# While x arrives: products with its high part ahead of those with its low part, weight pieces of two, two and four blocks, and the fourth x tile loaded sooner in halves

### Which function is being tuned?

```python
def reference(x, norm_mix_g, w_in, ...):
    h = x
    xn = rms_norm(h, norm_mix_g)
    proj = xn @ w_in      # split into q, k, v, iq, ik, iw, ch, cb, cc, gates
    attn = sparse_attention(q, k, v, iq, ik, iw)      # top 256 keys of each query by indexer score
    branch_a = attn @ w_attn_out
    branch_c = (cb * causal_dwconv(cc * ch, conv_w)) @ w_conv_out
    h = h + (g_a * branch_a + g_c * branch_c) @ w_o
    up = causal_dwconv(rms_norm(h, norm_ffn_g) @ w_up, ffn_conv_w)
    gt, val = split(up)
    h = h + (silu(gt) * val) @ w_down
    return rms_norm(h, norm_final_g)
```

### What was edited?

The first two weights come in pieces of two, two and four blocks in place of four and four, the second pieces ahead of the third x tile and the third pieces behind the fourth. The fourth x tile is loaded in halves. A tile's products are split into those with its high part (w_hi x_hi, w_lo x_hi), which wait for ScalarE alone, and those with its low part (w_hi x_lo); for tiles 1 to 6 those of "ik" with the low part come behind those of "k" with the high part. Squares and their additions begin one tile later, so that four squares and four additions are left behind the last tile in place of three. Four warm-up products run in place of five, and of the top-k rounds one more is left behind the halo mask (16 rounds ahead of it in place of 17), and two run before 18.

```diff
@@ -81,7 +81,7 @@
 
 DOWN_PARTS = {"dn_a": slice(0, HALF), "dn_b": slice(HALF, HALF + 256), "dn_c": slice(HALF + 256, D)}
 LAST_DOWN = 4
-HALVED_X = 3
+HALVED_X = 4
 EARLY_TILES = DOWN_PARTS["dn_c"].start // P
 EARLY_DOWN = 6
 
@@ -92,9 +92,9 @@
 
 
 
-EARLY_HALVES = [(C_IK, 0), (C_KEY[0], 0), (C_IK, 1), (C_KEY[0], 1)]
+EARLY_PIECES = [(c, n) for n in range(3) for c in (C_IK, C_KEY[0])]
 WHOLE = [c for c in SPLIT if c not in (C_IK, C_KEY[0])]
-HALF_BLOCKS = [slice(0, 4), slice(4, 8)]
+PIECE_BLOCKS = [slice(0, 2), slice(2, 4), slice(4, 8)]
 
 
 def lo_engine(c):
@@ -338,7 +338,7 @@
         gfin_in, res_in = sem("gfin_in"), sem("res_in")
         iw_in = sem("iw_in")
         x_loaded = {(d, n): sem(f"x_loaded{d}_{n}") for d in range(DT) for n in range(2 if d < HALVED_X else 1)}
-        early_loaded = {x: sem(f"early_loaded{x[0]}_{x[1]}") for x in EARLY_HALVES}
+        early_loaded = {x: sem(f"early_loaded{x[0]}_{x[1]}") for x in EARLY_PIECES}
         w_loaded = {a: sem(f"w_loaded{a}") for a in sorted(set(SLOT.values()))}
         w_hi_done = sem("w_hi_done")
         early_hi, early_lo = sem("early_hi"), sem("early_lo")
@@ -405,7 +405,7 @@
 
         def wait_early_low(eng, c, half):
 
-            eng.wait_ge(early_lo, EARLY_HALVES.index((c, half)) + 1)
+            eng.wait_ge(early_lo, EARLY_PIECES.index((c, half)) + 1)
 
         def wait_loaded(eng, c):
 
@@ -479,8 +479,8 @@
                     wait_output(sp, BEFORE[c])
                 sp.dma_start(w_raw[s][:].rearrange("p a b -> p (a b)"), wts[c]).then_inc(w_loaded[s], 16)
 
-            def load_half(c, n):
-                s, b = SLOT[c], HALF_BLOCKS[n]
+            def load_piece(c, n):
+                s, b = SLOT[c], PIECE_BLOCKS[n]
                 sp.dma_start(w_raw[s][:, b].rearrange("p a b -> p (a b)"),
                              wts[c][:, b.start * P:b.stop * P]).then_inc(early_loaded[c, n], 16)
 
@@ -488,14 +488,17 @@
                 for n, cols in enumerate(input_loads(d)):
                     sp.dma_start(x_in[:, d, cols], xT[d][:, cols]).then_inc(x_loaded[d, n], 16)
 
-            load_half(C_IK, 0)
+            load_piece(C_IK, 0)
             load_x(0)
-            load_half(C_KEY[0], 0)
+            load_piece(C_KEY[0], 0)
             load_x(1)
+            load_piece(C_IK, 1)
+            load_piece(C_KEY[0], 1)
             load_x(2)
-            load_half(C_IK, 1)
-            load_half(C_KEY[0], 1)
-            for d in range(3, DT):
+            load_x(3)
+            load_piece(C_IK, 2)
+            load_piece(C_KEY[0], 2)
+            for d in range(4, DT):
                 load_x(d)
             sp.dma_start(iw_raw[:].rearrange("p a b -> p (a b)"), iw_dram).then_inc(iw_in, 16)
             for p in range(HT):
@@ -577,15 +580,25 @@
                                  xg_lo[:, k, cols], k == 0, k == DT - 1)
                 return last
 
-            def first_products(name, c, k, gained=None):
+            def with_high(name, c, k, gained=None):
+
+
 
                 for n, cols in enumerate(input_steps(0) if gained and k == 0 else HALVES):
                     if gained and n < len(input_steps(k)):
-
+                        pe.wait_ge(gained_hi, gained + n)
+                    out = psum(name)[:, cols]
+                    T.matmul(out, w_hi[SLOT[c]][:, k], xg_hi[:, k, cols], start=k == 0 and cols.start % HALF == 0,
+                             stop=False)
+                    T.matmul(out, w_lo[SLOT[c]][:, k], xg_hi[:, k, cols], start=False, stop=False)
+
+            def with_low(name, c, k, gained=None):
+
+                for n, cols in enumerate(input_steps(0) if gained and k == 0 else HALVES):
+                    if gained and n < len(input_steps(k)):
                         pe.wait_ge(gained_lo, gained + n)
-
-                    last = three(psum(name)[:, cols], w_hi[SLOT[c]][:, k], w_lo[SLOT[c]][:, k], xg_hi[:, k, cols],
-                                 xg_lo[:, k, cols], k == 0 and cols.start % HALF == 0, k == DT - 1)
+                    last = T.matmul(psum(name)[:, cols], w_hi[SLOT[c]][:, k], xg_lo[:, k, cols], start=False,
+                                    stop=k == DT - 1)
                 if k == DT - 1:
                     ends(last, name)
 
@@ -597,16 +610,23 @@
                 T.matmul(psum("ssq")[:, 0:P], warm[:, 0:P], warm[:, 0:P], start=True, stop=True)
 
             wait_x(pe, 0, HALVES[0])
-            for n in range(5):
+            for n in range(4):
                 T.matmul(psum("ssq")[:, 0:2 * NQ], warm[:, 0:P], warm[:], start=True, stop=True)
 
+            first_blocks = [b.start for b in PIECE_BLOCKS]
             for k in range(DT):
-                if k % 4 == 0:
-                    wait_early_low(pe, C_IK, k // 4)
-                first_products("ik", C_IK, k, sum(len(input_steps(d)) for d in range(k)) + 1)
-                if k % 4 == 0:
-                    wait_early_low(pe, C_KEY[0], k // 4)
-                first_products(("k", 0), C_KEY[0], k)
+                gained = sum(len(input_steps(d)) for d in range(k)) + 1
+                if k in first_blocks:
+                    wait_early_low(pe, C_IK, first_blocks.index(k))
+                with_high("ik", C_IK, k, gained)
+                if k in (0, DT - 1):
+                    with_low("ik", C_IK, k, gained)
+                if k in first_blocks:
+                    wait_early_low(pe, C_KEY[0], first_blocks.index(k))
+                with_high(("k", 0), C_KEY[0], k)
+                if k not in (0, DT - 1):
+                    with_low("ik", C_IK, k, gained)
+                with_low(("k", 0), C_KEY[0], k)
 
             def token_squares():
 
@@ -944,10 +964,10 @@
                     A.copy(w_hi[SLOT[n]][:], w_raw[SLOT[n]][:]).then_inc(w_hi_done, 1)
                     split[0] += 1
 
-            def hi_half(c, n):
+            def hi_piece(c, n):
 
                 act.wait_ge(early_loaded[c, n], 16)
-                b = HALF_BLOCKS[n]
+                b = PIECE_BLOCKS[n]
                 A.copy(w_hi[SLOT[c]][:, b], w_raw[SLOT[c]][:, b]).then_inc(early_hi, 1)
 
             def sqrt(dst, src):
@@ -957,7 +977,7 @@
             act.dma_start(gain[:], gain_dram).then_inc(gain_in, 16)
             act.wait_ge(ones_set, 2)
             A.activation(small[:, 40:41], ones[:, 0:1], ACT.Sqrt).then_inc(table_ready, 1)
-            hi_half(C_IK, 0)
+            hi_piece(C_IK, 0)
             act.wait_ge(gain_in, 16)
 
             def square(d):
@@ -970,15 +990,15 @@
                     A.activation(xg_hi[:, d, cols], x_in[:, d, cols], ACT.Copy,
                                  scale=gain[:, d:d + 1]).then_inc(gained_hi, 1)
                 if d == 0:
-                    hi_half(C_KEY[0], 0)
-                if d == 2:
-                    hi_half(C_IK, 1)
-                    hi_half(C_KEY[0], 1)
-                if d >= 3:
-                    square(d - 3)
+                    hi_piece(C_KEY[0], 0)
+                if d in (1, 3):
+                    hi_piece(C_IK, (d + 1) // 2)
+                    hi_piece(C_KEY[0], (d + 1) // 2)
+                if d >= 4:
+                    square(d - 4)
             act.wait_ge(iw_in, 16)
             A.copy(iw_st[:, :, 0:ROW], iw_raw[:]).then_inc(iw_hi_done, 1)
-            for d in range(DT - 3, DT):
+            for d in range(DT - 4, DT):
                 square(d)
 
             wait_output(act, "ik")
@@ -1437,9 +1457,9 @@
                         low_part(dve, WHOLE[low[0]])
                     low[0] += 1
 
-            def lo_half(c, n):
-                dve.wait_ge(early_hi, EARLY_HALVES.index((c, n)) + 1)
-                s, b = SLOT[c], HALF_BLOCKS[n]
+            def lo_piece(c, n):
+                dve.wait_ge(early_hi, EARLY_PIECES.index((c, n)) + 1)
+                s, b = SLOT[c], PIECE_BLOCKS[n]
                 V.tensor_tensor(w_lo[s][:, b], w_raw[s][:, b], w_hi[s][:, b].bitcast(f32),
                                 ALU.subtract).then_inc(early_lo, 1)
 
@@ -1452,7 +1472,7 @@
                 step(newton, V.tensor_scalar(t, t, -0.5, 1.5, ALU.mult, ALU.add))
 
 
-            lo_half(C_IK, 0)
+            lo_piece(C_IK, 0)
             dve.wait_ge(gain_in, 16)
             gained = 0
 
@@ -1469,15 +1489,15 @@
                                            xg_hi[:, d, cols].bitcast(f32),
                                            ALU.mult, ALU.subtract).then_inc(gained_lo, 1)
                 if d == 0:
-                    lo_half(C_KEY[0], 0)
-                if d == 2:
-                    lo_half(C_IK, 1)
-                    lo_half(C_KEY[0], 1)
-                if d >= 4:
-                    add_square(d - 3)
+                    lo_piece(C_KEY[0], 0)
+                if d in (1, 3):
+                    lo_piece(C_IK, (d + 1) // 2)
+                    lo_piece(C_KEY[0], (d + 1) // 2)
+                if d >= 5:
+                    add_square(d - 4)
             V.tensor_tensor(xo[:], x_in[:, :, OWN:S], gain[:].unsqueeze(2).to_broadcast([P, DT, NT]),
```

(8 more changed lines are left out.)

### Where does the old version spend its time?

One profiled execution on the slowest core, in us unless ns is written; L12 is line 12 of the kernel. 1 busy time (PEld: TensorE's weight loads), 2 busy tenths in 40 slices (PEclk: granted clock), 3 DMA queues, 4 the chain that ended last, 5 costly groups with the idle time before them and its releaser, 6 DMA issues.

```text
span 357.9 us, 6309 instructions; the slowest of 8 cores (356.6 to 357.9 us)
## 1 busy us (share of the span) xinstructions
PE 347.0 (97%) x2498; PEld 321.6 (90%) x2498; DVE 281.0 (79%) x519; ACT 157.6 (44%) x242; POOL 106.1 (30%) x89
## 2 busy tenths in 40 slices
PE   8899999999999999999999999999999999999993
PEld 7688867789999998999988999999999999999983
DVE  2699689999999998999848884315777887886964
ACT  4796564532573227200488871133101122316932
POOL 0000102699799907700480000023002222220000
PEclk9999999999999999999999999999999999999999
DMA  7995430376999944033369425899999999679921
GB/s 157 349 328 180 144 118 3 117 224 196 293 298 335 324 191 171 2 117 117 119 197 297 136 80 161 241 341 327 309 312 326 347 333 329 212 211 274 318 80 60
DMA packets 23845, 77.61 MB, mean 217 GB/s; under 512 B 2812, under 2 KB 4612, under 8 KB 23688
## 3 DMA queue, kind: packets, MB, share of 16 engines
q1 hardware_dynamic: 22340, 73.78, 65.1%
q10 hardware_dynamic: 1476, 3.43, 3.3%
HBM read 74.29 MB, written 0.54 MB: 209 GB/s over the span
## 4 chain that ended last, share of the span: by engine, by line
PE 59%; DVE 28%; ACT 4%; DMA 3%; issue 2%; POOL 2%; SPq 1%; DVEq 0%; ACTq 0%; POOLq 0%
PE pair L564 32%; PE pair L554 7%; PE pair L555 7%; PE pair L556 7%; DVE score L1549 7%; DVE top L1548 7%; DMA x_in<-xT_dram 3%; DVE score L1535 3%; DVE rank_out L1564 2%; DVE tie_out L1568 2%; DVE rank_out L1566 2%; PE pair L831 2%; POOL v_st L1394 2%; PE pair L818 1%; SPq L489 1%
## 5 line engine op out<-in xcount | busy, mean ns | idle before, releaser
L564 PE MATMUL pair<-hg,w_raw 128*128 128x130 f32 x704 | 79.1, 274 | 0.0
L564 PEld LDWEIGHTS pair<-hg,w_raw 128*128 128x128 f32 x704 | 78.9, 190 | 0.0
L564 PE MATMUL pair<-xo,w_raw 128*128 128x130 f32 (+1 forms) x576 | 67.2, 276 | 0.5 <-ACT v_st L1149 0.5
L564 PEld LDWEIGHTS pair<-xo,w_raw 128*128 128x128 f32 x576 | 65.8, 191 | 1.3 <-ACT v_st L1149 1.0
L433 POOL TENSOR_TENSOR w_lo<-w_raw,w_hi 128x1024 fp32r<-128x1024 f32 x10 | 23.6, 2366 | 66.3 <-ACT w_hi L944 66.3
L1548 DVE MAX8 top<-score 128x8 f32<-128x1024 f32 x32 | 39.3, 1227 | 1.0
L1549 DVE MATCH_REPLACE8 score<-top,score 128x1024 f32<-128x1024 f32 x32 | 38.7, 1209 | 0.0
L554 PE MATMUL pair<-xg,w_hi 128*128 128x512 f32 (+1 forms) x81 | 32.4, 400 | 2.1 <-DVE w_lo L1443 1.2
L555 PE MATMUL pair<-xg,w_hi 128*128 128x512 f32 (+1 forms) x81 | 31.4, 387 | 0.0
L556 PE MATMUL pair<-xg,w_lo 128*128 128x512 f32 (+1 forms) x81 | 31.4, 387 | 0.0
L944 ACT CAST w_hi<-w_raw 128x1024 fp32r<-128x1024 f32 x29 | 29.5, 1047 | 2.8 <-DMA w_raw<-wts_dram 2.8
(11 more groups left out here) (252 smaller groups left out, 644.2 us busy)
## 6 DMA issues: line engine op xcount, KB each, us to landing
w_raw<-wts_dram SPq DMA_DIRECT2D x125, 512.0 KB, 8.0
x_in<-xT_dram SPq DMA_DIRECT2D x5, 512.0 KB, 10.7
k_st<-k_lo ACTq DMA_DIRECT2D x8, 256.0 KB, 5.8
x_in<-xT_dram SPq DMA_DIRECT2D x6, 256.0 KB, 7.9
w_raw<-wts_dram SPq DMA_DIRECT2D x4, 256.0 KB, 7.4
s_bc<-hs_dram ACTq DMA_DIRECT2D x1, 1024.0 KB, 4.2
x_res<-xT_dram SPq DMA_DIRECT2D x8, 65.0 KB, 3.3
cbias<-cbias_dram SPq DMA_DIRECT2D x1, 512.0 KB, 17.1
```

The lines of the kernel that those rows point to most:

```text
L564: last = T.matmul(out, w_raw[s][:, first_block + k], x[:, k, cols], start=k == 0, stop=k == blocks - 1)
```

### How fast was the old version?

| | before |
|---|---|
| time, median of 3 runs | 360.26 us (359.85 to 360.34) |
| the profiled execution: its own time, its span | 359.8 us, 357.9 us |
| spans of the 8 cores | 356.6 to 357.9 us |
| PE busy | 347.0 us, 97% of the span |
| DVE busy | 281.0 us, 79% |
| ACT busy | 157.6 us, 44% |
| DMA, mean | 217 GB/s |

### What was expected?

The prediction took TensorE, busy 97% of the span, as the bound, with the squares chain holding it in the head. 360.3 + 0.1 - 0.8 = 359.6 us, slightly less for an earlier fifth tile: 359.5 us, range 358.2 to 360.7.

### Did it help?

Change in run time: +1.1%.

The changed kernel took 363.98 us (executions of 363.88, 363.98 and 364.97; three others, 384 to 397 us, fell in a disturbed state of the chip and are left out, as the ratio leaves them out). The ratio to the kernel before is 1.011, with a 95% interval of 1.0086 to 1.0137: about 4 us slower.

What follows compares the result with a forecast made beforehand.

Steps and rivals of the forecast that it cites:

- finish the head 2 to 2.5 us sooner: Head of the kernel: with TensorE's early waits gone, its last product there comes 2 to 2.5 us earlier; little reaches the end.
- TensorE waits there: Ahead of the sums of squares: VectorE's later additions shift the time by -0.5 to +0.4 us, likeliest +0.1.
- Its own chain: VectorE's additions of squares: one more, 1.25 us, behind the sixth x tile; 13.5 us from near 20.5, ending near 34.0.
- the landing of the fifth x tile: x loads in the head: the fifth tile lands, and ScalarE starts it, near 17.2 us in place of 17.67.
- The moved top-k rounds: Halo mask one round (2.5 us) sooner on VectorE: TensorE's 0.8 us wait for halo probabilities goes, reaching the end.
- The strongest way to slower: x loads: shorter packets and three more issues land the fifth tile 1 us later, giving 360.9 us; slower overall had 0.13.

### Why was the prediction wrong?

The forecast was 359.5 us, slightly faster than 360.3; the kernel took 364 us.

The main cause of the loss is the granted clock of TensorE behind a new wait. TensorE gets through the products of the head sooner, reaches the sums of squares early and stands 2.0 to 2.6 us; behind that wait its clock is 1.2 GHz in place of 2.4 for some microseconds on all eight cores. From the first ssq product to the end a core then takes 324.7 to 326.8 us (mean 325.4). The kernel before, with the top-k rounds of the change alone, keeps its clock and takes 322.9 us. The clock thus costs 2.5 us on the mean core and 3.6 us on the worst three, among them the slowest, which sets the time. With only this wait built into the kernel before, by two unused additions, the clock fell on eight of eight cores and the stretch took 325.6 us; with TensorE busy on unused products through the same wait it fell on none in this part, and the stretch took 323.4 us. The Trainium skill, "TensorE: Matmul & The Clock Gate", section on the HAM clock gate, says that the engine runs at 1.2 or 2.4 GHz by how busy it has been of late; the trace agrees, with 1.00 ahead of the wait and 0.50 behind it.

Point by point:

- TensorE was to finish the head 2 to 2.5 us sooner, and little of it to reach the end, since the sums of squares hold it. Right in kind. It came 1.6 us sooner (30.45 against 32.0 us, mean of the cores), and none of it reached the end. On the slowest core TensorE ran without a stop from the fourth tile on, as forecast, but the waits ahead of it did not all go: it still stood 0.81 us for a high part and 0.66 us for a low weight piece.
- At the sums of squares: "TensorE waits there: -0.5 to +0.4 us, likeliest +0.1." This is the step that failed, in two ways. By the forecast's own numbers TensorE stands there for 2 us and more, since it comes 2 to 2.5 us sooner and the sums do not; it did stand 2.0 to 2.6 us. The forecast counted only by how much the sums themselves shift, and priced the work behind the idle time at the speed it had before. That left out 2.5 us on the mean core. It also put the sums only 0.1 us later, when they came 1.1 us later (34.9 against 33.8 us). Its own chain, with the additions ending at 34.0 where TensorE had gone on at 33.73, gave about 0.3.
- Most of that second error is the landing of the fifth x tile. The forecast said that it would land, and its high part begin, near 17.2 us in place of 17.67. It began at 17.5 to 18.8 us, 18.1 in the mean of the cores, where the cores had averaged 17.7 before. From there on the sum held: VectorE's last addition was reckoned 16.8 us behind that point and came 16.7 us behind it (18.76 to 35.47 us on the slowest core). Against the kernel before, some 0.4 of the 1.1 us are the tile and 0.7 the fourth square and its addition, now behind it.
- The moved top-k rounds were to take away a wait of 0.8 us for the halo row's probabilities, and that to reach the end. Right: with the rounds alone moved, the kernel measured 0.9973 of the kernel before (0.9947 to 1.0000), and its cores gain 0.8 us in the part behind the sums. The mean of the eight spans fell from 357.8 us over 20 executions to 357.1 over 10.
- The strongest way to slower was named as a fifth tile landing 1 us later, 360.9 us. The tile was late, by 0.4 us against the kernel before and by 0.9 us against the forecast; the time went well past that mark because of the clock.

The account on the mean core: 1.1 us later sums, plus 2.5 us for the clock, less 0.8 us for the top-k rounds, is 2.8 us; the mean span grew by 2.7 us, from 357.5 to 360.2. The 2.5 us are what is left once the top-k rounds are taken off, so this sum closes almost by itself. Two other readings give the same size: on the slowest core the sums and the chunk of products behind them took 6.8 us in place of 3.5, and between the idle and the filled wait lie 2.2 us on the mean core. The time is that of the slowest core, which had the longer fall of the clock: 361.9 against 357.9 us.

Other runs bear on the share of each part. The changed kernel with TensorE kept busy in the wait measured 1.005 of the kernel before in place of 1.011. With the square order of before it still waited 1.6 us, still lost the clock on seven cores, and measured 1.006, so the fourth square behind the last tile has a share as well. With the sums one chunk later, so that real work fills most of the wait, it measured 1.0008 (0.9987 to 1.0028). What stays open is why the clock also falls now and then behind much shorter waits: with the sums one chunk later it fell on six cores, on one of them behind 0.1 us. It was not tried whether the new order of products or the new weight pieces gain anything once no wait is left. In the runs made they gained nothing: the kernel before with the top-k rounds alone moved measured 0.9973, and the whole change with its wait mostly filled by real work 1.0008.

### What carries over to other kernels?

Before work is moved forward on the engine that is nearly always busy, look for the next thing it will wait for: what it gains up to there turns into idle time, and the first microseconds behind idle time on TensorE may run at half speed. Price a new wait on TensorE by the wait and by a slower stretch behind it, here 1.8 to 3.6 us behind a wait of 2.5 us. Fill it with work that stands behind it in the order: one chunk of real products pulled ahead of the sums took back nearly the whole loss (1.0008 of the kernel before in place of 1.011).

### What did the runs show of the hardware?

- How long the clock stays low differs from core to core within one execution, in two sizes after the change: behind waits of 2.0 to 2.6 us the rest of the kernel took 324.7 to 324.8 us on five cores and 326.4 to 326.8 us on three. With the ssq products put one chunk later and one by one among the products of the index weights it stayed low longer still on one core, whose rest took 325.3 us where the others took 321.2 to 322.9 us.
- Short waits ahead of the ssq products were enough on some cores: with the sums one chunk later and up to 0.8 us idle the clock fell on six of eight, and with the wait of the changed kernel filled by unused products, but for at most 0.4 us, on two of eight. In the profiled execution of the kernel before, where the ssq products follow without a wait, it fell on none. The length of the wait alone does not tell whether the clock falls: with the ssq products among those of the index weights it fell on core 2 behind an idle time of 0.9 us and not on core 3 behind 2.3 us.
- The fall can come after TensorE is at work again: with the sums one chunk later the products begin at 34.37 us on core 0, and the granted clock is low only from 37 us on.
